# Down weights of each expert in two loads of 2 MB instead of four of 1 MB

### What is the reference?

```python
def expert_block(args):                      # for every expert e with its tokens
    e, tok, w = args
    xb = xt[tok]
    gu = xb @ w_gu[e] + b_gu[e]              # 1024 x 2048 weights: 8 MB
    gate = jnp.minimum(gu[:, :D_EXPERT], SWIGLU_LIMIT)
    up = jnp.clip(gu[:, D_EXPERT:], -SWIGLU_LIMIT, SWIGLU_LIMIT)
    act = gate * jax.nn.sigmoid(SWIGLU_ALPHA * gate) * (up + 1.0)
    y = act @ w_dn[e] + b_dn[e]              # 1024 x 1024 weights: 4 MB
    return (y * w[:, None]).astype(h.dtype)
```

### Which lines change?

The down weights of an expert are loaded in two loads of four row groups each. A load takes four neighbouring rows of the matrix per partition, 16 KB in one piece, where a chunk took two, 8 KB. A load is issued when TensorE has used the second of the two chunks that it replaces, and TensorE waits before each chunk for the half that holds it. The matmuls and their chunks stay, and so do the gate and up loads.

```diff
+DN_LOADS = 2
...
-        s_dnl = [[sem(f"s_dnl{e}{c}") for c in range(DN_CHUNKS)] for e in range(2)]
+        s_dnl = [[sem(f"s_dnl{e}{c}") for c in range(DN_LOADS)] for e in range(2)]
...
-            def load_dn(i, par, c):
-                kk = KT // DN_CHUNKS
+            def load_dn(i, par, h):
+
+                kk = KT // DN_LOADS
                 src = dn_v[2 * i + par] if isinstance(i, int) else dn_v[bass.ds(2 * i + par, 1)].rearrange("e p h m n -> (e p) h m n")
-                sp.dma_start(dn_slot[:, kk * c:kk * c + kk, :], src[:, c // 2, 2 * (c % 2):2 * (c % 2) + 2, :]).then_inc(s_dnl[par][c], 16)
+                sp.dma_start(dn_slot[:, kk * h:kk * h + kk, :], src[:, h]).then_inc(s_dnl[par][h], 16)
...
             def next_dn(i, par):
-                for c in range(DN_CHUNKS):
+                for h in range(DN_LOADS):
+                    c = DN_CHUNKS // DN_LOADS * (h + 1) - 1
                     xc = use_by_extra_blocks(c)
                     sp.wait_ge(s["dn_used"], i * (2 * DN_CHUNKS) + (par * DN_CHUNKS + c + 1))
                     sp.wait_ge(s["xdnc"], xc)
-                    load_dn(i + par, 1 - par, c)
+                    load_dn(i + par, 1 - par, h)
...
                 for c in range(DN_CHUNKS):
-                    pe.wait_ge(s_dnl[e][c], 16 * loaded)
+                    pe.wait_ge(s_dnl[e][c * DN_LOADS // DN_CHUNKS], 16 * loaded)
                     down_chunk(c).then_inc(s["dn_used"], 1)
```

More of the change, by code:

```diff
@@ L402, in _ @@
             sp.wait_ge(s["op"], 12)
-            for c in range(DN_CHUNKS):
-                load_dn(0, 0, c)
+            for h in range(DN_LOADS):
+                load_dn(0, 0, h)
             sp.wait_ge(s["nx_ok"], 1)
```

### What did one profiled run look like?

How to read it: one execution, slowest core, us unless ns; L and a number is a source line. 1 busy time by engine, 2 the same in 40 slices (tenths; PEclk the granted TensorE clock), 3 DMA queues, 4 the chain that set the end, 5 groups by cost and what they waited for, 6 DMA issues and landing times.

```text
span 1141.4 us, 14791 instructions
## 1 busy us (share of the span) xinstructions
PE 1065.2 (93%) x5422; PEld 461.9 (40%) x5423; DVE 242.1 (21%) x736; ACT 149.8 (13%) x314; POOL 26.9 (2%) x51
## 2 busy tenths in 40 slices
PE   7999897989999999999999989999999999999995
PEld 6777545333344332333333323434333334343332
DVE  3354745210111111111111201111111111111123
ACT  2043501110011010101010010101010101010120
POOL 2000300000000000000000000000000000000000
PEclk9999897999999999999999989999999999999998
DMA  9723429949999999999999999999999999999994
GB/s 312 266 109 75 183 113 387 424 185 401 426 425 427 425 428 423 426 427 426 426 427 425 427 407 412 428 425 427 425 425 427 426 422 426 427 427 426 426 426 163
DMA packets 49267, 426.32 MB, mean 374 GB/s; under 512 B 5065, under 2 KB 8954, under 8 KB 16442
## 3 DMA queue, kind: packets, MB, share of 16 engines
q1 hardware_dynamic: 48666, 425.37, 90.1%
q10 hardware_dynamic: 576, 0.61, 0.2%
HBM read 424.91 MB, written 1.05 MB: 373 GB/s over the span
## 4 chain that ended last, share of the span: by engine, by line
PE 61%; DMA 33%; DVE 3%; ACT 1%; issue 1%; SPq 1%; DVEq 0%; ACTq 0%
PE PB L788 59%; DMA WB<-in_w_down_dram 28%; DMA WB<-in_w_gate_up_dram 3%; DMA WB<-in_w_in_dram 1%; PE PB L1149 1%; DVE S L1556 0%; PE PB L887 0%; DVE S L1814 0%; SPq L337 0%; DVE WB L1475 0%; DVE S L1590 0%; DVE K L1805 0%; DVE X L1595 0%; DVE K L1573 0%; SPq L345 0%
## 5 line engine op out<-in xcount | busy, mean ns | idle before, releaser
L788 PE MATMUL PB<-WB,S 128*64 128x512 f32 (+5 forms) x3456 | 754.6, 591 | 38.3 <-DMA WB<-in_w_down_dram 30.2
L788 PEld LDWEIGHTS PB<-WB,S 128*64 128x64 f32 (+2 forms) x3456 | 253.4, 139 | 518.0 <-issue 444.5
L1691 DVE TENSOR_SCALAR S<-PB 128x512 f32<-128x512 f32 (+1 forms) x34 | 23.5, 691 | 483.9 <-PE PB L788 483.9
L788 PE MATMUL PB<-S 32*64 32x512 f32 (+5 forms) x464 | 108.4, 586 | 2.3 <-ACT S L707 1.4
L1733 DVE COPY S<-PB 64x512 f32<-64x512 f32 x31 | 21.2, 684 | 279.3 <-PE PB L788 279.3
L711 ACT ACTIVATE S<-S 128x512 f32<-128x512 f32 x32 | 20.2, 630 | 457.4 <-DVE S L1691 457.4
L788 PEld LDWEIGHTS PB<-S,X 128*128 128x128 f32 x512 | 62.6, 200 | 13.3 <-issue 12.2
L788 PE MATMUL PB<-S,X 128*128 128x128 f32 x512 | 66.7, 286 | 1.0 <-DVE S L1634 1.0
L788 PE MATMUL PB<-S,WB 128*128 128x256 f32 (+2 forms) x336 | 60.3, 377 | 0.9 <-ACT S L552 0.5
L788 PEld LDWEIGHTS PB<-S 32*64 32x64 f32 (+5 forms) x464 | 33.0, 147 | 64.7 <-issue 59.5
L788 PEld LDWEIGHTS PB<-S,WB 128*128 128x128 f32 (+1 forms) x336 | 46.5, 170 | 12.1 <-issue 2.0
(11 more groups left out here) (218 smaller groups left out, 333.3 us busy)
## 6 DMA issues: line engine op xcount, KB each, us to landing
WB<-in_w_gate_up_dram SPq DMA_DIRECT2D x128, 2048.0 KB, 25.5
WB<-in_w_down_dram SPq DMA_DIRECT2D x128, 1024.0 KB, 21.9
WB<-in_w_in_dram SPq DMA_DIRECT2D x3, 2048.0 KB, 15.5
WB<-in_w_in_dram SPq DMA_DIRECT2D x1, 2144.0 KB, 10.5
WB<-in_w_in_dram SPq DMA_DIRECT2D x2, 1024.0 KB, 10.7
WB<-in_w_out_dram SPq DMA_DIRECT2D x2, 1024.0 KB, 10.5
WB<-in_w_out_dram SPq DMA_DIRECT2D x1, 2048.0 KB, 8.0
WB<-in_w_in_dram SPq DMA_DIRECT2D x1, 1040.0 KB, 12.0
```

The source lines that it names most:

```text
L788: return mm_(o, l, r, start=start, stop=stop, skip_group_check=True)
L1691: ts(g, gate, LIMIT, None, ALU.min).then_inc(s[g_ok], 1)
```

### How fast was the old version?

| what | before |
|---|---|
| median of 3 runs | 1144.64 us (1142.88 to 1147.21) |
| the profiled execution: time, span of the profile | 1143.77 us, 1141.4 us |
| TensorE (PE) busy | 1065.2 us, 93% |
| share of the 16 DMA engines that the weight queue took | 90.1% |
| HBM read | 424.91 MB |
| chain that ended last | PE 61%, DMA 33% (down weights 28%, gate and up weights 3%) |
| idle time of the main PE group (L788) | 38.3 us, of which 30.2 us ended by down weights |
| down loads | 128 of 1024 KB, median 21.9 us from issue to landing |
| gate and up loads | 128 of 2048 KB, median 25.5 us from issue to landing |

### Faster or slower?

Change in run time: +0.29%.

| | before | after |
|---|---|---|
| median of 20 runs | 1143.93 us (1141.18 to 1147.21) | 1147.57 us (1144.66 to 1149.23) |
| ratio | | 1.0029, 95% interval 1.0021 to 1.0037 |
| span of the profiled execution | 1141.4 us | 1146.2 us |
| idle of the main PE group, ended by down weights | 30.2 us, 46 waits | 34.5 us, 23 waits |
| weight queue: packets, share of 16 engines | 48666, 90.1% | 39450, 89.1% |

The time rose by 3.6 us between the medians (their quotient is 1.0032; the ratio in the table is estimated from all runs), where 5.3 us was forecast; 1147.57 us lies in the range. The sum had put two things at nothing, and they have opposite signs.

The account below looks back on a forecast made before the run. The prediction took the weight stream to bound the kernel and summed 1.83 + 1.94 + 1.83 = 5.6 us around the two extra blocks, less some 0.3 us. It forecast 1150.0 us, range 1146.0 to 1153.5.

Parts of the forecast that it names:

- The sum: Whole kernel: 1.83 us at the first dip, 1.94 + 1.83 us at the second, less some 0.3 us for smoother restart.
- The stream bounds the kernel, and over a full queue neither a later issue nor a later use costs: Plain experts: the weight stream sets the pace, TensorE has 2.7 us to spare per expert, and both delays cost nothing.
- TensorE runs one chunk later after each landing: After an expert's last down landing TensorE has two chunks to do, not one, so it runs 1.94 us later.
- The first load after an empty queue comes one chunk later: Down loads around the two extra blocks: asked for after two chunks of use instead of one, 1.83 us later each time.
- After the second extra block the stream is full to the last gate and up load: From the second dip to the last gate and up landing: the stream stays full, so no further cost was counted.
- The costs around the two extra blocks: Two dips before down loads: restart 1.83 us later at the first; TensorE 1.94 us late plus 1.83 us at the second.
- Nothing was expected from the larger pieces: Down loads: 16 KB pieces gain nothing, as gate and up weights moved 426 GB/s and 8 KB down pieces 429 GB/s.

### Why was the prediction right in direction and where its sum failed?

The main cause of the slowdown is that the weight stream, which sets the pace of the kernel, stands empty longer when down weights are released and awaited by halves. It does so in dips, short stretches in which the weight queue runs empty: near 270 and 670 us, around the two experts with an extra block, and near 935 us. With the coarse issues and waits alone, in the old pieces of 8 KB, the kernel took 1150.65 us, a ratio of 1.0053 (1.0038 to 1.0067) to the kernel before. The whole change took 1147.57 us, ratio 1.0029 (1.0021 to 1.0037): the larger pieces move the stream faster and give part of the loss back, though how much of it is not settled.

- **The stream bounds the kernel, and over a full queue neither a later issue nor a later use costs.** Right. In plain experts, with pieces of 8 KB and the coarse issues, the coarse waits or both, the rate stayed at 426 GB/s and the experts 29.51 to 29.53 us apart. With the whole change TensorE's waits per expert went from 2.7 us to 1.84 + 1.15 = 3.0 us, and the rate did not fall.
- **TensorE runs one chunk later after each landing.** Right as a mechanism. With TensorE's wait by halves as the only change the kernel took 1147.44 us, ratio 1.0030 (1.0018 to 1.0042).
- **The first load after an empty queue comes one chunk later.** Right as a mechanism. With the release in pairs as the only change it took 1146.83 us, ratio 1.0025 (1.0012 to 1.0038). The prediction had 5.3 us for all this; both parts together, in pieces of 8 KB, measured 6.7 us.
- **After the second extra block the stream is full to the last gate and up load.** Wrong, and this is what was missing from the cost. At about 930 us the order of issue changes, and the down loads are the next in the queue with nothing behind which they could hide. In the kernel before, the first of them was issued 5.1 us ahead of the landing of the last earlier load, after the change 0.8 us ahead. From 926 to 952 us the rate fell from 426 to 386 GB/s, 2.6 us lost. The forecast looked at the places where the queue already ran dry, not at those where it nearly did.
- **The costs around the two extra blocks.** They were put at 1.83 us for the first and 1.94 + 1.83 = 3.77 us for the second, less 0.3 us in all; the time lost grew by 1.3 and 3.2 us. At the first, the down issue fell 2.5 us later (267.66 to 270.12 us), of which 0.7 us stood from before: 1.75 us is the one chunk forecast, and the rates show 1.3 us of it. At the second, the 1.94 us by which TensorE comes late did not show at the down loads, where the prediction put it, but a step earlier: the gate and up loads were issued at 664.42 us instead of 662.49 us, and from 660 to 668 us the loss grew by about 2.1 us. At the down loads it grew by about 1.1 us and not by 1.83 us. TensorE's clock goes some way to explain that: its 32 matmuls of the extra block just ahead took 5.65 us after the change and 6.34 us before, 0.7 us less, which brings the release forward. Such differences come and go between executions: at the first extra block the granted clock of 254 to 266 us was 0.72 in three profiled executions, those before and after the change among them, and 0.86 in three others, and the 32 matmuls there took between 5.16 and 5.87 us.
- **Nothing was expected from the larger pieces.** Wrong. The forecast compared 426 GB/s over 17 us of gate and up weights with 429 GB/s over 8 us of down weights. Short stretches scatter too much for that: the 4 us stretches from 900 to 924 us, over a full queue, moved between 408 and 442 GB/s in the kernel before. The landings were the better ruler and stood in the same trace: 2.49 us per 1 MB in 8 KB pieces, 4.90 us per 2 MB in 16 KB pieces. After the change an expert arrived in 29.37 us instead of 29.53 us, and the rate from 300 to 640 us was 428 instead of 426 GB/s. With two loads of 2 MB but 8 KB pieces it was 29.53 us and 426 GB/s again, so the piece size and not the number of loads does it. Worked out over about 27 experts this is 4.2 us, an estimate. In the medians it showed as 3.1 us against the kernel with small pieces in four loads (1150.65 us) and not clear of noise against the one with small pieces in two (1148.47 us, ratio 1.0033, 1.0019 to 1.0047); what stays open is how much of the gain reaches the end.
- **The sum.** 5.3 us was forecast, 3.6 us measured. The dips that were forecast grew by 4.5 us; two missed terms of opposite sign, 2.6 us and about -4.2 us, partly cancelled. By these readings of the profiled execution that makes some 2.8 us. That the time came as near as it did is in part luck.

The Trainium skill, page "DMA: Bandwidth & Descriptors", section "Why small descriptors are slow (HBM only)", says that a packet carries about 3 cycles of fixed overhead beside a beat per 32 bytes. In this case a piece is one packet: the change took 9216 packets out of the weight queue, 256 pieces for each of 32 experts, and 16 packets under 512 B for each of 64 loads. An estimate from that page: 515 cycles for 16 KB against 518 for two times 8 KB, 0.6% of the down weights' 4 x 2.49 = 10.0 us, 0.06 us per expert. The sign agrees with the trace; the trace has 0.155 us, and it decides.

### What carries over to other kernels?

When loads pass through one queue that is usually full, as here, merging them is free in the plain stretches and costs where the queue is empty or nearly so. List for each change of pace or order how far ahead of the queue's running empty the next load is issued, and look at the small margins as well as at the dips that the trace already shows. A coarser wait of the consumer counts as a later release too. Compare transfer rates by the distance of landings, one period against another, rather than by GB/s over short windows: a difference of 0.5% per expert adds up to an estimated 4.2 us here, more than any one dip grew by.

### What did the runs show of the hardware?

- Pieces of 16 KB per partition went about 1.6% faster than those of 8 KB on the down weights: 0.155 us less on 10.0 us per expert, with the number of loads making no difference (29.53 us per expert with 8 KB pieces in four loads and in two).
- Loads over 64 of the 128 partitions were ruinous in this stream. With each 2 MB half sent as two loads of 1 MB to partitions 0 to 63 and 64 to 127 the kernel took 1707.04 us; the 16 DMA engines counted as fully busy while they moved 205 GB/s in some stretches and 391 in others. The Trainium skill, page "SBUF — State Buffer", section "Door 1: The DMA port swizzle (why `[64,N]` ≈ `[32,N]`)", says that DMA bandwidth follows how many of 16 ports the partitions reach, and that partition bit 6 picks between the two ports of a cluster, so that 64 neighbouring partitions reach 8 of them. Half the rate agrees with the trace's 205 GB/s while down loads were under way; why the stream moved less at other times too (299 GB/s from 848 to 856 us) was not tried.
- In the dip near 935 us the cost followed how far ahead of the last earlier landing the first down load was issued. Issued 5.1 us ahead it cost nothing (426 GB/s), 2.7 us ahead it cost 0.7 us with the release in pairs and 1.6 us with the wait by halves, and 0.8 to 1.0 us ahead it cost 1.6 to 2.6 us in the three kernels that have both.
- Where TensorE resumed after 2.4 us of idle time in an extra block, the granted clock was 0.50, the lower level of 1.2 GHz, from 672 to 676 us in the kernels before and after.
